# First layer's attention: a head's six query tiles in the order 0, 1, 4, 2, 3, 5

## What was changed

The units of a head are listed by a tuple. With six query tiles (first layer) the tuple is 0, 1, 4, 2, 3, 5 in place of 0 to 5, so a head is long, long, short, long, long, short; the four heads follow each other as before. The same list sets the order on all engines. The instructions, their shapes and their number are the same. The second layer, with four query tiles, is unchanged.

```diff
-    units = [(h, q) for h in range(4) for q in range(nt)]
+    tiles = (0, 1, 4, 2, 3, 5) if nt == NT else range(nt)
+    units = [(h, q) for h in range(4) for q in tiles]
     NU = len(units)
```

## The computation

```python
def _ctx_attn(q, k, v, scale, sink=None):            # context queries: 256 keys
    s = jnp.einsum("bhgqd,bhkd->bhgqk", q, k, preferred_element_type=jnp.float32) * scale
    ...
    p = jax.nn.softmax(s, axis=-1)[..., :k.shape[2]].astype(v.dtype)
    return jnp.einsum("bhgqk,bhkd->bhgqd", p, v)

for l in range(DEPTH):                               # DEPTH = 2
    with_ctx = l < DEPTH - 1
    ...
    oa, oa_c = _mixer_full_gqa(...)                  # latent queries: keys cat([kl, kcx]), 512 + 256
    ob, ob_c = _mixer_mla(...)                       # the same widths
    ow, ow_c = _mixer_window_gqa(...)                # own and neighbour tiles, 256 or 384, + 256
    on, on_c = _mixer_neighbourhood(...)             # 512 + 256, with a bias
    mix = jnp.concatenate([oa, ob, ow, on], axis=-1) @ w_out[l]
    x = x + g1 * _rms_norm(mix, post_mix_g[l])
    ...                                              # mixture of experts
```

## Where the time went without the edit

| | |
|---|---|
| time, median of 3 runs | 3040.35 us (3038.57 to 3040.62) |
| the profiled execution's own time | 3041.88 us |
| its span | 3040.0 us |
| granted TensorE clock, mean | 0.938 |
| TensorE (PE) busy | 2679.9 us, 88% |
| VectorE (DVE) busy | 1127.6 us, 37% |
| ScalarE (ACT) busy | 573.9 us, 19% |

### Its profile

The page is one execution under the profiler, slowest core; times in us unless marked ns, Lnnn a source line. Parts: engine busy times, 40 slices in busy tenths (PEclk is TensorE's granted clock), DMA queues, the critical chain, the costliest instruction groups (busy, mean ns, idle before and its releaser), DMA issues. The chain is left out here.

```text
span 3040.0 us, 44462 instructions
## 1 busy us (share of the span) xinstructions
PE 2679.9 (88%) x13497; PEld 1377.5 (45%) x13498; DVE 1127.6 (37%) x3287; ACT 573.9 (19%) x1306; POOL 388.8 (13%) x312
## 2 busy tenths in 40 slices
PE   6998989896879999999996588989976999899994
PEld 3576565644423333333332376666642333333331
DVE  3444361623333333333332643451432332233223
ACT  2223241311011111111111331331210111111111
POOL 1000001001012222222221200001010122122121
PEclk8999999996989999999998798999978999999997
DMA  6120303015187998999993402202144899998983
GB/s 269 42 87 29 111 15 137 1 42 190 52 338 244 367 321 289 329 320 333 329 364 92 174 1 87 84 36 88 36 149 200 329 395 393 383 401 284 377 325 104
DMA packets 109106, 619.26 MB, mean 204 GB/s; under 512 B 22864, under 2 KB 27216, under 8 KB 69328
## 3 DMA queue, kind: packets, MB, share of 16 engines
q1 hardware_dynamic: 75312, 530.30, 44.2%
q0 software_dynamic: 33696, 87.63, 11.8%
HBM read 578.84 MB, written 77.99 MB: 216 GB/s over the span
## 5 line engine op out<-in xcount | busy, mean ns | idle before, releaser
L1463 PE MATMUL ps<-wgu,xT 128*64 128x512 f32 x3584 | 814.8, 608 | 42.0 <-DMA wgu<-in_exp_gu 32.3
L1463 PEld LDWEIGHTS ps<-wgu,xT 128*64 128x64 f32 x3584 | 255.6, 139 | 506.4 <-issue 493.8
L1472 PE MATMUL ps<-wd,hiddenT 128*64 128x512 f32 x1824 | 420.1, 603 | 13.0 <-issue 12.6
L537 PE MATMUL ps<-w_in,hT 128*128 128x512 f32 (+5 forms) x1152 | 373.3, 483 | 14.7 <-PEq L487 3.7
L1394 POOL DMA_INDIRECT ffn_rows<-Y,six x114 | 182.5, 1601 | 1125.8 <-issue 683.0
L1620 DVE TENSOR_TENSOR hidden<-silu,ps 128x256 f32<-128x256 f32 x112 | 47.2, 421 | 711.2 <-ACT silu L1560 711.2
L537 PEld LDWEIGHTS ps<-w_in,hT 128*128 128x128 f32 x1152 | 219.1, 197 | 158.2 <-issue 138.6
L1472 PEld LDWEIGHTS ps<-wd,hiddenT 128*64 128x64 f32 x1824 | 124.0, 137 | 228.8 <-issue 228.8
L1560 ACT ACTIVATE silu<-ps 128x256 f32<-128x256 f32 x112 | 43.0, 384 | 805.7 <-PE ps L1463 805.7
L1614 DVE TENSOR_SCALAR Y<-ps,wc 128x512 f32<-128x512 f32 x114 | 85.6, 751 | 201.5 <-PE ps L1472 201.5
L1555 ACT ACTIVATE Y<-ps,wc 128x512 f32<-128x512 f32 x114 | 78.3, 687 | 419.4 <-PE ps L1472 419.4
(11 more groups left out here) (461 smaller groups left out, 2884.9 us busy)
## 6 DMA issues: line engine op xcount, KB each, us to landing
wgu<-in_exp_gu SPq DMA_DIRECT2D x128, 2048.0 KB, 13.5
wd<-in_exp_d SPq DMA_DIRECT2D x128, 1024.0 KB, 13.1
ada_start<-in_ada_w SPq DMA_DIRECT2D x8, 1024.0 KB, 8.5
w_in<-in_w_in SPq DMA_DIRECT2D x4, 2048.0 KB, 10.6
w_in<-in_w_out SPq DMA_DIRECT2D x4, 2048.0 KB, 12.5
aw_0A<-in_ada_w SPq DMA_DIRECT2D x6, 1024.0 KB, 4.9
aw_0B<-in_ada_w SPq DMA_DIRECT2D x6, 1024.0 KB, 4.9
aw_0C<-in_ada_w SPq DMA_DIRECT2D x6, 1024.0 KB, 4.8
```

The costliest lines, as they stand in the source:

```text
L537: last = pe.matmul(pp[i % 2][:, at:at + c1 - c0], hT[:, k, i * P:(i + 1) * P], wg[g % 2][:, k, c0:c1], start=(k == 0), stop=(k == KD - 1))
L1463: last = pe.matmul(ps[h * HB:(h + 1) * HB, 0, :], xT[:, k, h * HB:(h + 1) * HB], wgu[w[h]][:, k, :], start=(k == 0), stop=(k == KD - 1))
L1472: last = pe.matmul(ps[h * HB:(h + 1) * HB, 1 + c, :], G[:, f, h * HB:(h + 1) * HB], wd[w[h]][:, f, c * 512:(c + 1) * 512], start=(f == 0), ...
```

## Forecast, written ahead of the run

TensorE was taken to set the pace, its critical wait ended by ScalarE's copy. Added waits of 4.4 us in A, 4.4 in B, 2.4 in C and 3.2 in D gave +14.4: 3054.5 us, range 3047 to 3060.

## On the chip

The edit cost 1.1% of the run time.

| | before | after |
|---|---|---|
| median of 4 runs, us | 3040.48 | 3073.39 |
| lowest to highest, us | 3038.57 to 3042.16 | 3069.30 to 3076.02 |
| span of the profiled execution, us | 3040.0 | 3067.4 |
| granted TensorE clock, mean | 0.938 | 0.931 |

The ratio is 1.0107, with a 95% interval of 1.009 to 1.0125: the change makes the kernel about 33 us slower. The profiled execution of the changed kernel took 3069.3 us, the lowest of its four.

A forecast was written before the change was run, and what follows sets the result against it.

The forecast's parts named there:

- TensorE would wait for a copy that stands behind the next unit's long exponentials: Unit loop, group B: values after long scores can't start before 3.95 us, so TensorE idles from 2.8 to 4.0.
- The length of a triple of units at full clock: Unit loops: 8.8 us against 8.27 in B, same rhythm in A, 9.5 in D; C some 15.8 a head.
- this term: Loop of group C, VectorE nearly full: some 15.8 us a head against 15.23, +2.4 us.
- the sum: All four loops: +4.4 us in A, +4.4 in B, +2.4 in C, about +3.2 in D; +14.4 reaches the end.
- The case named for the other side, 3024 us: Steps around the paired short units: idle 0.5 us each vanishes, saving 1 us a head, 16 in all; faster, chance 0.05.

## Looking back

### Why the prediction had the waits and missed the clock

The prediction said slower, by 14.4 us, 3054.5 us in a range of 3047 to 3060 (3040.35 and 14.4 are 3054.75). The kernel took 3073.4, 33 us more than before. The main cause has two halves: the new order makes TensorE wait longer for ScalarE's copy, about 16 us over the four loops, and this idle time lowers TensorE's granted clock inside the loops of C and D, which costs about as much again. With the waits in all groups filled with useless matmuls the new order cost about 17 us in place of 33. "Triple" below stands for three units in a row, long, long, short; a head is two of them.

- **TensorE would wait for a copy that stands behind the next unit's long exponentials: right.** ScalarE takes its work in the order of the program. In B the copy of a long unit that follows a short one starts 3.38 us after the long scores, before and after the change alike, and the values at 4.01 us, where 3.95 was forecast as the earliest. With a short unit's scores as the only thing between, TensorE idles for 1.06 us in B and 1.77 in D. The Trainium skill says, in "TensorE: Matmul & The Clock Gate", section "Architectural detail: the array is 16× 32×32, not 1× 128×128", that ScalarE and VectorE are strict first-in-first-out. The traces agree: putting that copy ahead of the exponentials in the program cut the wait in B to 0.37 us and brought the new order to within 2.2 us of the old (both with the bounds test named below).

- **The length of a triple of units at full clock: right in A, B and D, too short in C.** Forecast were 8.8 us in A and B, 9.5 in D and 15.8 for a head of C; measured were 8.86, 9.59 and 16.12, against 8.27, 9.18 and 15.23 before. In C that is +0.9 a head where +0.6 was forecast; the prediction called VectorE nearly full there, but it was busy 48.8 of the loop's 64.8 us, and gave this term without its working. Over eight triples or four heads the growth is 4.7 us in A, 4.7 in B, 3.6 in C and 3.3 in D: 16.3 us, where the sum had 14.4.

- **The sum was taken at full clock: this is the step that failed.** It priced every wait at its own length and held the rest of TensorE's work unchanged. The loops of A, B, C and D in fact grew by 3.2, 5.6, 8.3 and 13.1 us, 30.2 in all. Taking off the triples at full clock leaves about 10 us in D, 5 in C and 1 in B, whose first 4 us were at 0.59, while A grew by 1.5 us less than its triples, since its entry was at a lower clock in the profiled execution of the kernel before. In D one triple took 9.59 us at granted clock 1.00 and the next 12.87 us at 0.73, with the same 54 matmul records. Over D's whole loop the granted clock was 0.98 before the change and 0.87 after it, and TensorE was busy 73.8 us with what had taken it 66.0.

- **That TensorE's idle time is what takes the clock was tested, not only argued.** These runs carry one more edit, a bounds test in the expert stages; the old order with that edit took 3048.2 us, and they are compared with it. With the new order in D alone the clock fell there to 0.86 over 62 us, and the kernel lay 16 us above the old order. With the same order and the same awaited copy, but 15 useless matmuls in each wait, the clock stayed at 1.00, D's loop lasted 80.5 us instead of 89.6, and the kernel lay about 3 us above the old order, close to the 3.3 us of D's longer triples. With the new order in A and B alone, C and D kept the full clock inside their loops, so the low clock is not passed on from stage to stage. With all four groups in the new order and their waits filled, C and D were at 1.00 over their whole loops, and the four loops took 301.1 us against 313.7 in the changed kernel. The Trainium skill tells of a matmul kernel of another kind (bf16, cycling through banks of PSUM, TensorE's output memory), in "TensorE: Matmul & The Clock Gate", section "A second HAM failure mode: psum-queue depth-cycling": there "the PE micro-idles between MM groups frequently enough that HAM oscillates". HAM is its name for the monitor that sets this clock. D's trace agrees, with waits of 1.76 us and a clock that goes from 1.00 to 0.50 and back several times.

- **The case named for the other side, 3024 us: it did not come.** It had ScalarE's copy keep up once the two short units stood apart. The profile of before already showed the copy at 3.38 us behind the long scores, and that did not move.

- **Open.** Why A and B, with waits of 1.06 us in 8.86, kept the full clock inside their loops while D, with 1.77 in 9.59, did not, is not shown; nor is why some of D's long waits were followed by full clock (the values behind them took 1.55 us at 570.8 and at 625.4 us) and others by the low one (2.72 us at 580.4 us). C fell in two stretches and recovered. How much the old order would gain from the copy put ahead was not run. The differences of some us outside the loops (-2.8 in the pair of profiles) were not taken apart.

### What to carry to other kernels

In a software pipeline with a fixed order on each engine, write down for each pair of neighbours what one engine issues ahead of the result that another waits for: a short unit next to a long one shortens the cover, and not the wait. When a change adds idle time to TensorE in a loop, price it twice: once as the wait, and once as the chance that the granted clock falls for the work around it; the price at the lower level can be read from any stretch of the trace that runs at it. If the order must stay, look at the awaited copy's place in its own engine's program: with the new order, moving it ahead took off about 31 us of the 33.

### What the runs showed of the hardware

- The clock fell inside D's loop, in which no wait of TensorE was over 1.8 us and which moved next to no data. At granted clock 0.50 twelve 64-column value matmuls took 2.72 us instead of 1.55, six turns 1.49 instead of 0.83.
- Work of no use made a kernel faster: 120 more matmuls in D, turns of the identity, took 12.8 us off the median of the whole (3064.2 to 3051.4 us) and, in the profiles, 9.1 us off D's loop (89.6 to 80.5 us). With these turns in the waits the clock stayed at 1.00.
- The triple in which the clock fell (0.73 on average) took 12.87 - 9.59 = 3.3 us longer than the one before it, almost twice the wait of 1.77 us that stands in it.
